# Order of the first loads and the first statistics in a hybrid decoder layer on eight cores

**Profile.** How to read it: one execution, slowest core, us unless ns; L and a number is a source line. 1 busy time by engine, 2 the same in 40 slices (tenths; PEclk the granted TensorE clock), 3 DMA queues, 4 the chain that set the end, 5 groups by cost and what they waited for, 6 DMA issues and landing times.

```text
span 3929.5 us, 51459 instructions; the slowest of 8 cores (3887.4 to 3929.5 us)
## 1 busy us (share of the span) xinstructions
PE 3276.5 (83%) x15640; PEld 1452.3 (37%) x15640; DVE 1584.8 (40%) x2427; ACT 1369.4 (35%) x2248; POOL 791.8 (20%) x936
## 2 busy tenths in 40 slices
PE   2899997777577868999948999977775877799998
PEld 1344444232133334444424444432322333344443
DVE  1354344131346555344234533531314564643333
ACT  3011134636435454101250111545462545621115
POOL 0010103031044440100230111031301444301113
PEclk8789999888785759999978999998887666699999
DMA  5233321010020102433442333110101110223332
GB/s 123 30 43 36 38 36 17 1 17 1 1 28 3 21 9 30 51 36 36 66 160 30 49 42 43 25 11 6 12 1 18 10 12 12 25 30 36 41 43 91
DMA packets 256850, 129.40 MB, mean 33 GB/s; under 512 B 228816, under 2 KB 233040, under 8 KB 256592
## 3 DMA queue, kind: packets, MB, share of 16 engines
q0 software_dynamic: 243776, 86.00, 20.0%
q1 hardware_dynamic: 12816, 40.11, 3.0%
HBM read 195.30 MB, written 16.78 MB: 54 GB/s over the span
## 4 chain that ended last, share of the span: by engine, by line
PE 71%; ACT 11%; issue 7%; DVE 6%; DMA 3%; POOL 1%; SPq 1%; ACTq 0%; DVEq 0%; POOLq 0%
PE pall L525 16%; PE pall L531 16%; PE pall L546 14%; PE pall L599 4%; PE pall L657 4%; PE pall L700 3%; PE pall L659 3%; PE pall L719 3%; DMA U<-w_in 2%; PE pall L637 2%; PE pall L688 2%; ACT junk L802 2%; PE pall L623 2%; ACT U L953 1%; ACT U L891 1%
## 5 line engine op out<-in xcount | busy, mean ns | idle before, releaser
L851 ACT ACTIVATE tmpf<-pall 128x512 f32<-128x512 f32 x352 | 210.0, 597 | 1518.7 <-PE pall L525 1518.7
L525 PE MATMUL pall<-hT,U 128*128 128x512 bf16 x2816 | 694.8, 391 | 36.8 <-ACT tmpf L851 24.8
L531 PE MATMUL pall<-hT,U 128*128 128x512 bf16 x2816 | 681.8, 386 | 0.1
L1036 DVE TENSOR_TENSOR U<-tmpf,pall 128x512 bf16<-128x512 f32 x352 | 242.0, 688 | 1021.3 <-PE pall L531 968.6
L546 PE MATMUL pall<-U 128*128 128x512 bf16 x2816 | 630.5, 385 | 0.0
L1027 DVE SCALAR_TENSOR_TENSOR x_sb<-pall,x_sb 128x512 f32<-128x512 f32 x640 | 441.1, 691 | 159.3 <-PE pall L546 89.5
L525 PEld LDWEIGHTS pall<-hT,U 128*128 128x128 bf16 x2816 | 280.9, 100 | 388.8 <-issue 93.3
L531 PEld LDWEIGHTS pall<-hT,U 128*128 128x128 bf16 x2816 | 279.8, 99 | 347.8 <-issue 48.1
L546 PEld LDWEIGHTS pall<-U 128*128 128x128 bf16 x2816 | 278.1, 99 | 336.6 <-issue 37.8
L599 PE MATMUL pall<-hT,U 128*128 128x512 bf16 x1280 | 316.9, 397 | 57.7 <-DMA U<-w_in 51.1
L891 ACT ACTIVATE U<-pall 128x1024 bf16<-128x1024 f32 (+1 forms) x320 | 282.7, 895 | 188.3 <-PE pall L637 186.8
(11 more groups left out here) (85 smaller groups left out, 2829.4 us busy)
## 6 DMA issues: line engine op xcount, KB each, us to landing
U<-ffn_gate POOLq DMA_DIRECT2D x88, 256.0 KB, 4.5
U<-ffn_up POOLq DMA_DIRECT2D x88, 256.0 KB, 6.5
U<-ffn_down POOLq DMA_DIRECT2D x88, 256.0 KB, 6.8
x_sb<-x SPq DMA_DIRECT2D x32, 512.0 KB, 10.5
y<-acc SPq DMA_DIRECT2D x32, 512.0 KB, 2.7
U<-w_in POOLq DMA_DIRECT2D x40, 256.0 KB, 4.8
U<-w_out POOLq DMA_DIRECT2D x16, 256.0 KB, 8.5
tmpf<-ffn_norm SPq DMA_DIRECT2D x4, 512.0 KB, 3.8
```

Source lines behind the costliest of these rows:

```text
L525: ins = e.matmul(pb[k], lhsT=wg_r[:, c % 3, dc, :], rhs=hT[:, dc, ts], start=dc == 0, stop=dc == 7)
L531: ins = e.matmul(pb[2 + k], lhsT=wu_r[:, c % 3, dc, :], rhs=hT[:, dc, ts], start=dc == 0, stop=dc == 7)
L1036: e.tensor_tensor(out=aT[:, c % 8, tq * 512:(tq + 1) * 512], in0=sg[:, k, :], in1=pb[2 + k], op=ALU.mult).then_inc(dve_aT, 1)
```

**Old kernel.**

| what | value |
|---|---|
| time, median of 3 runs | 4289.16 us |
| lowest and highest of them | 3904.91 and 4367.94 us |
| the profiled execution: its time, and its span | 3931.06 us, 3929.5 us |
| TensorE matmuls busy | 3276.5 us (83% of the span) |
| VectorE, ScalarE, GpSimd busy | 1584.8, 1369.4, 791.8 us |
| chain that ended last | TensorE 71%, ScalarE 11%, issue 7%, VectorE 6%, DMA 3% |
| mean granted TensorE clock of the core shown | 0.864 |

**Task.**

```python
def rmsnorm(x, g):
    xf = x.astype(jnp.float32)
    y = xf * lax.rsqrt(jnp.mean(xf * xf, axis=-1, keepdims=True) + EPS)
    return (y * g.astype(jnp.float32)).astype(x.dtype)

def swiglu(x, w_gate, w_up, w_down):
    return (jax.nn.silu(x @ w_gate) * (x @ w_up)) @ w_down
...
x = x + 0.5 * swiglu(rmsnorm(x, ffn1_norm[l]), ffn1_gate[l], ffn1_up[l], ffn1_down[l])
h = rmsnorm(x, mix_norm[l]); proj = h @ w_in[l]
lam = exp(sum(lambda_q1 * lambda_k1)) - exp(sum(lambda_q2 * lambda_k2)) + lambda_init
... # differential attention (uses lam) and dilated attention, then
x = x + concat(A, B) @ w_out[l]
x = x + 0.5 * swiglu(rmsnorm(x, ffn2_norm[l]), ffn2_gate[l], ffn2_up[l], ffn2_down[l])
return rmsnorm(x, final_norm)
```

**Change tried.** SyncE issues blocks 0 to 3 of x, then the constants and the lambda vectors, then waits until the up weights of the first chunk have landed (`d_wu[0]`; the gate weights stand ahead of them in GpSimd's queue) and only then issues blocks 4 to 15. ScalarE forms the statistics of blocks 0 to 3 first, without waiting for the lambda vectors; those of blocks 4 to 7, 8 to 11 and 12 to 15 stand behind the SiLU of the first chunk in quarters 0, 1 and 2. The lambda computation of VectorE moves to a function that is called once, ahead of the products of the first quarter.

```diff
@@ block.sync
         sp_gain(e, 0)
-        for t in range(1, NT):
+        for t in range(1, 4):
             sp_x(e, 0, t)
...
         e.dma_start(out=gcol[:], in_=subln.rearrange("o e -> e o")).then_inc(d_lam, 16)
+
+        e.wait_ge(d_wu[0], 16)
+        for t in range(4, NT):
+            sp_x(e, 0, t)
@@ act_ffn
             e.activation(out=sg[:, k, :], in_=pb[k], func=AF.Silu).then_inc(act_silu, 1)
+            if f == 0 and c == 0 and tq < 3:
+                for t in range(4 * tq + 4, 4 * tq + 8):
+                    act_stat(e, 0, t)
@@ block.scalar
+        e.wait_ge(dve_init, 1)
+        for t in range(4):
+            act_stat(e, 0, t)
         e.wait_ge(dve_init, 3)
         e.activation(out=lams[:, 2:4], in_=lams[:, 0:2], func=AF.Exp).then_inc(act_lam, 1)
-        for t in range(NT):
-            act_stat(e, 0, t)
@@ dve_ffn_head
                 if t > max(turned, 4 * tq):
                     dve_turn(e, tn, t - 1)
+            if f == 0 and tq == 0:
+                dve_lambda(e)
             for c in range(NHEAD):
                 dve_gate(e, f, c, tq)
@@ block.vector
-    @block.vector
-    def _(e):
-        e.memset(onesb[:], 1.0)
-        e.memset(epsc[:], EPS).then_inc(dve_init, 1)
+    def dve_lambda(e):
+
         e.wait_ge(d_lam, 80)
         e.tensor_tensor(out=lamt[:, 0, :], in0=lamt[:, 0, :], in1=lamt[:, 1, :], op=ALU.mult)
...
         e.wait_ge(dve_init, 5)
+
+    @block.vector
+    def _(e):
+        e.memset(onesb[:], 1.0)
+        e.memset(epsc[:], EPS).then_inc(dve_init, 1)
         for s in range(NSEQ):
```

**Effect.** Faster: a run takes 0.63% less time than it did.

The change took 3878.39, 3878.81 and 3878.86 us; the kernel before, beside it, 3901.58 and 3904.91 us. The ratio is 0.9937, with a 95% interval of 0.9908 to 0.9966: 24.6 us, 0.6%.

What follows compares the result with a forecast made beforehand. Bound by TensorE over the whole run (71% of the last-ending chain), which waits at the start; 34 + 12 - 6 - 4 = 36 us off the mean of 3904.91 and 3931.06 us gives 3882 us, range 3840 to 4290 us.

Steps and rivals of the forecast that it cites:

- the first gate matmul near 25 us: Start of the first sequence: with 12 blocks held back, block 3 at 14 us, first weights at 18 us, then this matmul.
- 2 us a group: First three groups: four statistics (7.2 us) and two 1.28 us table loads each, mostly beside matmuls; 6 us in all.
- the 34 us credited to the earlier first matmul: Kernel start: first gate matmul near 25 us instead of 59.49 us, counted as 34 us of gain.
- 12 us for a shorter first group: Between groups 1 and 2: the 35.6 us before shrinks toward the next pair's 23.2 us, a gain of 12 us.
- the weights of the later chunks, put at 4 us: Second and third chunks' weights, now loading beside the held-back blocks: an estimated cost of 4 us.
- The slower case, 3930 us: Later weights and table loads stretch the first three groups by 15 us each while the start gains only 20 us.
- The upper bound of 4290 us: Top of the forecast range for the whole run, set to carry much of the before kernel's scatter, up to 4367.94 us.

**Why the prediction was right and wrong.**

**The main cause.** The kernel was 24.6 us faster (ratio 0.9937, 0.9908 to 0.9966) because ScalarE no longer sits until 48 us in front of its first statistics, waiting for the lambda vectors. Moving that wait alone, with the old order of the loads and all statistics in front, gave 0.9934 (0.9911 to 0.9956). Keeping the wait in front and taking the other parts of the change, which issue the lambda vectors before most of x (the hold and the interleaved statistics among them), gave 0.9937 (0.9921 to 0.9953). Each half takes away enough of the same wait, and the two don't add.

**Right: the direction, the rough size and the first step.** The forecast was a gain of about 1%, within 2%, from the end of ScalarE's wait, and the first gate matmul near 25 us; it came at 22.6 to 26.5 us. Two table loads and four statistics in each of the first three groups were put at 2 us a group. The second and third of them took 24.3 to 24.7 us with the change and 21.1 to 22.6 us on six cores of the kernel before (granted clock 0.75 to 0.78 from 95 to 142 us), so nearly 3 us a group. The core that the forecast was read from took 23.2 us for the second of them, at 0.68.

**Wrong: the 34 us credited to the earlier first matmul as a gain by itself.** The prediction added 34 us for the earlier start and 12 us for a shorter first group. The first is not a gain by itself. With the lambda wait alone moved, group 1 (the three tiles of the first 512 tokens) began at 45.5 to 48.8 us, over 20 us later than with the change, and the time was the same. There group 1 waited for a constant until 41 us on the slowest core and then ran through in 22 us, since the weights were nearly there, and group 2 began at 67.8 to 71.3 us; with the change group 1 started at 22.6 to 26.5 us, stood still in front of the third chunk's weights, and group 2 began at 54.2 to 68.3 us. What counts is the last load that a group needs.

**The term that was mis-sized: the weights of the later chunks, put at 4 us.** On the core that ended last TensorE stood 9.82 us in front of the third chunk's gate weights and 7.16 us in front of its up weights, 17 us together. With 12 blocks released at 23 us beside them, the up weights were used at 55.3 us on that core and at 39.5 us on the earliest; its second group began 14.2 us later (68.33 against 54.15 us). Holding blocks 8 to 15 until these weights had landed brought them into use by 43.1 us and the second group to 56.8 us at the latest, in two runs, which shows that these blocks delayed them. So the first group, which was to lose 12 us and pay 6 for its weights and statistics, did not shrink from 35.6 us on the last core: it grew to 42.2 us, while on the core with the earliest weights it took 28.0 us. The terms up to the second group add up to 40 us; it came 26.8 us earlier on the last core, and the 13 us that are missing are about what the waits for weights cost beyond their 4 us. The forecast was read from one core, and the time is that of the slowest of eight.

**The forecast time, 3882 us, was met by two errors that cancel.** Its base was the mean of the lowest time, 3904.91 us, and of the profiled execution, 3931.06 us. In that execution two cores had a mean granted clock of 0.82 from 160 to 300 us, where the others had 1.00, and took up to 33 us longer than the shortest for the part behind the head (3769 against 3736 us), 23 us of it in the first 28 products behind the head (175 against 152 us); the view of TensorE in that stretch, core 5 and then core 7 (busy, instructions, granted clock, DMA share, GB/s):

```profile
160.00:300.00 140.00, 140.00 (x542) 0.82 0.35 42
...
160.00:300.00 140.00, 140.00 (x651) 1.00 0.38 45
```

The base was 15 us too high (3918 against 3903 us), the gain 11 us too large (36 against 24.6 us). That 3882 us lies 3 us from the measured time is luck. The slower case, 3930 us, does not share this base: it is 25 us above 3904.91 us, and from the mean it would have been 3943 us. The upper bound of 4290 us came from the scatter of whole executions and says nothing about the change.

**What stays open.** Holding blocks 8 to 15 back levelled the heads: the latest ended 12 us earlier, the time fell by some 3 us, with intervals that overlap (0.9929, 0.9913 to 0.9945). Without the hold the time was 10 us longer (0.9964), of which the latest head explains 2 (the mean of the heads, 7). Both times the rest lies behind the head, and the traces show where, almost all of it in the attention. From the last product of the first FFN to the first product of the second, the second sequence took 966.8 to 968.0 us on 23 of the 24 cores of the three kernels that form all statistics in front (the kernel before, the lambda part alone, the change without interleaving), and 969.9 to 981.2 us on all 40 cores of the five runs with interleaved statistics, the change among them (970.7 to 974.3 us). The one exception, 973.7 us, is the slowest core with the lambda part alone. So against the lambda part alone the change gains 4 us in the head on the mean of the cores and loses 3 us there. The code of this stretch is the same in all of them; why its time differs, no run here shows.

**What to carry to other kernels.**

Before adding up gains at a kernel's start, look for the last thing that must have arrived before the engine can run without stopping; an earlier first instruction is worth nothing unless that comes earlier too. A wait for a tiny load is priced mostly by when the load is issued, so issue it ahead of the large ones or use its result later; either is enough. With several cores, read the landing of the loads on all of them: the time is that of the slowest core, here the one on which they came last.

**What the runs showed of the hardware.**

- Two loads of 512 bytes took 9.5 to 18.5 us to land, and most of what the new order saved was in their issue. The vector gcol, one 4-byte element to each of 128 partitions, landed 14.2 to 17.3 us after its issue behind 16 blocks and 10.0 to 16.0 us after it behind 4, over the eight cores (16.4 and 16.0 us on the two cores shown, issued at 29.73 and 12.16 us). For the constant invf it was 16.8 to 18.5 us and 9.5 to 12.8 us. The issue of gcol came some 19 us earlier (28.4 to 30.3 us before, 8.1 to 12.2 us after), since SyncE had spent 17.66 us issuing 15 blocks, as the timeline of before shows.

```profile
2.44 17.66 SPq L304 DMA_DIRECT2D x_sb<-x  x15
...
29.73 4.87 SPq L317 DMA_DIRECT2D gcol<-subln_gain  x1
```

Their rows among the loads of before (KB, us to landing):

```profile
invf<-c_invf SPq DMA_DIRECT2D x1, 0.5 KB, 17.7
gcol<-subln_gain SPq DMA_DIRECT2D x1, 0.5 KB, 16.4
```

And invf's with the change:

```profile
invf<-c_invf SPq DMA_DIRECT2D x1, 0.5 KB, 10.9
```

- One load can be held up by a few of its sixteen parts. Of the third chunk's up weights on the core that ended last, twelve of the sixteen landing signals came by 30.0 us, and the last four at 41.8 to 55.1 us. With blocks 8 to 15 held back the last came at 39.6 and 35.5 us on that core, in two runs. The Trainium skill, in "DMA: Bandwidth & Descriptors" (Latency and other measured facts), says that two of the sixteen DMA engines are usually slower than the others; the trace shows four late parts, but not by which engines.
- A switch of ScalarE's table cost 1.28 us and next to nothing around it. In the change's second interleaving, on the core that ended last, the instruction ahead of it ends at 73.69 us, the load begins at 73.77 us and the next activation at 75.06 us:

```profile
73.50 0.19 ACT L806 ACTIVATION_READ_ACCUMULATOR junk<-x_sb 128x1 f32 x1
73.77 1.28 ACT L810 ACT_TABLE_LOAD   x1
...
75.06 0.30 ACT L810 ACTIVATE rstd<-ss,epsc 128x1 f32<-128x1 f32 x1
```

The Trainium skill, in "ScalarE: Activation LUTs" (What ACT_TABLE_LOAD costs), gives 1283 ns for the load, which agrees, and 1380 ns for a drain on top of it, of which these rows show nothing.
